# First expert pair: tokens picked from SBUF rows by one-hot products, gather of pair 0 and the constant products around it dropped

**Profiler page.** One profiled execution on the slowest core, in us unless ns is written; L12 is line 12 of the kernel. 1 busy time (PEld: TensorE's weight loads), 2 busy tenths in 40 slices (PEclk: granted clock), 3 DMA queues, 4 the chain that ended last, 5 costly groups with the idle time before them and its releaser, 6 DMA issues. The chain is left out here.

```text
span 1865.2 us, 22641 instructions
## 1 busy us (share of the span) xinstructions
PE 1758.0 (94%) x8550; PEld 1066.3 (57%) x8550; DVE 732.4 (39%) x1549; ACT 384.4 (21%) x659; POOL 87.0 (5%) x103
## 2 busy tenths in 40 slices
PE   6999999999889989999999999999999899999997
PEld 3666666756556744433366666676665576543334
DVE  2163155766333333321144333566563242432214
ACT  1023021224321031111121131222441201211112
POOL 0000000000000001111000000000110000111110
PEclk9999989999999999999989999989999999899998
DMA  8656443242676948999945664224447673599994
GB/s 325 210 195 236 170 114 118 83 171 78 190 246 246 375 159 345 425 420 425 379 156 213 215 203 147 88 87 140 145 142 232 230 294 167 185 418 423 423 421 158
DMA packets 116077, 438.13 MB, mean 235 GB/s; under 512 B 19450, under 2 KB 60698, under 8 KB 88706
## 3 DMA queue, kind: packets, MB, share of 16 engines
q1 hardware_dynamic: 94786, 413.28, 59.3%
q10 hardware_dynamic: 12256, 13.19, 2.1%
q0 software_dynamic: 8928, 10.22, 1.6%
HBM read 428.53 MB, written 30.41 MB: 246 GB/s over the span
## 5 line engine op out<-in xcount | busy, mean ns | idle before, releaser
L395 PE MATMUL ps<-s_proj_and_h,w_in_tiles 128*128 128x320 f32 x1280 | 350.6, 434 | 1.6 <-DVE s_proj_and_h L241 1.5
L395 PEld LDWEIGHTS ps<-s_proj_and_h,w_in_tiles 128*128 128x128 f32 x1280 | 241.2, 190 | 116.1 <-issue 14.7
L187 PE MATMUL ps<-s_proj_and_h,w_in_tiles 128*128 128x320 f32 x960 | 289.0, 450 | 9.0 <-PEq L1460 6.7
L187 PEld LDWEIGHTS ps<-s_proj_and_h,w_in_tiles 128*128 128x128 f32 x960 | 183.7, 197 | 90.3 <-issue 26.2
L2334 PE MATMUL ps<-s_proj_and_h,t_ex_xf 128*64 128x512 f32 x1024 | 226.0, 594 | 3.0 <-ACT t_ex_xf L2515 1.7
L2334 PEld LDWEIGHTS ps<-s_proj_and_h,t_ex_xf 128*64 128x64 f32 x1024 | 73.8, 137 | 145.2 <-issue 143.1
L1942 PE MATMUL ps<-s_proj_and_h,w_merge 128*128 128x320 f32 x512 | 139.5, 435 | 0.0
L1942 PEld LDWEIGHTS ps<-s_proj_and_h,w_merge 128*128 128x128 f32 x512 | 98.2, 192 | 41.4 <-issue 1.4
L2359 PE MATMUL ps<-w_down_slots,t_ex_hf 128*64 128x512 f32 x512 | 116.9, 598 | 2.5 <-DVE t_ex_hf L2481 1.0
L2479 DVE TENSOR_TENSOR t_ex_hid<-t_ex_hid,ps 128x256 f32<-128x256 f32 x32 | 13.5, 421 | 232.2 <-ACT t_ex_hid L2527 232.2
L211 PE MATMUL ps<-s_k_causal,s_k_ones 128*128 128x320 f32 x190 | 72.5, 530 | 7.3 <-PEq L1828 4.0
(11 more groups left out here) (486 smaller groups left out, 2010.4 us busy)
## 6 DMA issues: line engine op xcount, KB each, us to landing
s_proj_and_h<-w_gate_up SPq DMA_DIRECT2D x56, 2048.0 KB, 21.3
w_in_tiles<-w_in SPq DMA_DIRECT2D x140, 512.0 KB, 3.7
w_down_slots<-w_down SPq DMA_DIRECT2D x60, 1024.0 KB, 19.4
w_mod_panels<-w_mod SPq DMA_DIRECT2D x32, 1024.0 KB, 7.9
page_keys<-pages_k SPq DMA_DIRECT2D x128, 144.0 KB, 3.3
s_proj_and_h<-w_gate_up SPq DMA_DIRECT2D x16, 1024.0 KB, 18.7
w_merge<-w_branch SPq DMA_DIRECT2D x14, 1024.0 KB, 5.0
s_proj_and_h<-w_mod SPq DMA_DIRECT2D x8, 1024.0 KB, 15.9
```

The costliest lines, as they stand in the source:

```text
L187: mm = pe.matmul(K.ps[:, self.BANKS[i % 2], 0:T], self.win[:, j, k, :], K.h[:, k, :], start=(k == 0), stop=(k == KD - 1))
L395: mm = pe.matmul(K.ps[:, n % BANKS, 0:T], win[:, j, k, :], K.h[:, k, :], start=(k == 0), stop=(k == KD - 1))
```

**Starting point.**

| what | us |
|---|---|
| median of three runs (1863.51 to 1867.57) | 1863.59 |
| this profiled execution's span | 1865.2 |
| TensorE busy (share) | 1758.0 (94%) |
| VectorE, ScalarE, GpSimd busy | 732.4, 384.4, 87.0 |
| expert gate/up products (L2334, 1024 instructions, both layers) | 226.0 |
| first layer: last ScalarE instruction of the router stage ends | 696.48 |
| first layer: products of lists 0 and 1 (L2314, 24 instructions), start and duration | 700.27, 4.41 |
| the same in the second layer | 1604.08, 3.75 |
| second layer: constant products (L211) that end the router stage, start and duration | 1598.25, 3.97 |

**Task.**

```python
def hier_moe(h, lp):
    xf = h.reshape(bsz * T, D)
    g_prob = softmax(xf @ lp['moe_w_grp'] + lp['moe_b_grp']);  g_top, g_idx = top_k(g_prob, 1)
    e_prob = softmax(the chosen group's 8 of (xf @ lp['moe_w_rt'] + lp['moe_b_rt']));  e_top, e_idx = top_k(e_prob, 2)
    combine = one_hot(expert_id) weighted by g_top * e_top / sum(e_top)
    hid = silu(einsum('nd,edf->nef', xf, lp['moe_w_gate'])) * einsum('nd,edf->nef', xf, lp['moe_w_up'])
    return einsum('nef,ne,efd->nd', hid, combine, lp['moe_w_down'])
```

**Modification.** The gather of pair 0 goes. In its place TensorE multiplies the router's rows in SBUF with the one-hot tile of the first four experts (its first two experts are pair 0): for each of 8 chunks of 128 features three accumulating products over the 320 tokens, straight into the layout that `xf` is copied from. These stand ahead of the list products. The four constant products at the end of the router stage and the five behind the list products go. VectorE copies `xf` ahead of making the lists. The gather of pair 1 waits until the rows in SBUF have been read. For a pass after the first (there is none with these inputs) the rows are loaded back from DRAM, behind a branch on SyncE and TensorE. Semaphores of the attention stages are cleared at the start of the merge stage and used again.

```diff
@@ router_stage, TensorE
             mm.then_inc(s("rt_counts"), 1)
-            keep_warm(K, pe, 0, 4)
@@ experts_stage, SyncE
             with sp.If(turn > 0):
+                for r, (t0, n) in enumerate(REG):
+                    sp.dma_start(R.hT[0:n, r, :], K.d["h_rows"][t0:t0 + n]).then_inc(s("tokens_back"), 16)
@@ experts_stage, GpSimd
             pool.wait_ge(s("lists_ready"), 1)
-            gather(0)
+            pool.wait_ge(s("x_turned1"), 1)
             gather(1)
@@ experts_stage, TensorE
+            def pick_x(half):
+                for k in range(4):
+                    c0 = (4 * half + k) * P
+                    for r, (_, n) in enumerate(REG):
+                        mm = pe.matmul(K.ps[:, X + half, k * P:(k + 1) * P], R.hT[0:n, r, c0:c0 + P],
+                                       pick[0:n, 0, r, 0:2].rearrange("p e c -> p (e c)"), start=(r == 0), stop=(r == 2))
+                mm.then_inc(s(f"x_turned{half}"), 1)
+            with pe.If(turn > 0):
+                pe.wait_ge(s("tokens_back"), 48)
+            pe.wait_ge(s("pick_ready"), 1)
+            for half in range(2):
+                pick_x(half)
             list_slots(0)
             list_slots(1)
-            keep_warm(K, pe, DN + 1, 5)
-            for half in range(2):
-                turn_x(0, half)
@@ experts_stage, VectorE
             choose(0)
             choose(1)
+            copy_x(0)
             lists(0)
             lists(1)
-            copy_x(0)
@@ merge_stage, SyncE
+            K.retire(sp, ATTENTION_ONLY)
@@ build
                     merge_stage(K, l, wb, R)
+                    spare.extend(retired)
```

More of the change, by code:

```diff
@@ L1861 @@
 MERGE_SLOTS = 4
+ATTENTION_ONLY = ("krope_ready", "mla_normed", "mla_sq", "mla_root", "krope_turned", "ckv_tm", "ckv_tm_copied", "v_done",
+                  "q_head_done", "q_rope_read", "q_abs_done", "q_nope_copied", "k_nope_done", "k_nope_copied")
 def open_gates(K, n):
@@ L2287, in _ @@
             for b in range(2):
-                pool.wait_ge(K.lsem(f"x_loaded{b}"), ALL)
+                pool.wait_ge(K.lsem(f"x_loaded{b}"), ALL - 16 * (1 - b))
                 pool.wait_ge(K.lsem(f"y_stored{b}"), ALL - 16 * b)
@@ L2298, in turn_x @@
                 if half == 0:
-                    pe.wait_ge(K.lsem(f"x_loaded{p % 2}"), 16 * (p // 2 + 1))
-                if p:
-                    pe.wait_ge(s(f"xf_ready{half}"), p)
+                    pe.wait_ge(K.lsem(f"x_loaded{p % 2}"), 16 * ((p + 1) // 2))
+                pe.wait_ge(s(f"xf_ready{half}"), p)
                 for k in range(4):
@@ L2643, in build, with retire @@
             "x_loaded0", "x_loaded1", "y_stored0", "y_stored1", "h_stored", "n1_sum")}
+        spare, retired = [], []
         def sem(name):
             if name not in phase_sems:
-                phase_sems[name] = phase[0].enter_context(nc.semaphore(name))
+                phase_sems[name] = spare.pop() if spare else phase[0].enter_context(nc.semaphore(name))
             return phase_sems[name]
+        def retire(sp, names):
+            gone = [phase_sems.pop(name) for name in names]
+            for run in runs(gone):
+                sp.sem_clear(run)
+            retired.extend(gone)
         def end_phase(layer_too):
@@ L2657, in end_phase @@
             phase_sems.clear()
+            spare.clear()
+            retired.clear()
             phase[0].close()
@@ L2660, in end_phase @@
             K.vc, K.ac = Chain(sem("dve_step")), Chain(sem("act_step"))
-        K.sem, K.lsem = sem, layer_sems.get
+        K.sem, K.lsem, K.retire = sem, layer_sems.get, retire
         K.tile = lambda name, shape, dt=F32, **where: nc.sbuf_tensor(f"{name}_{K.layer}", shape, dt, **where)
```

**After the run.** New time over old: 1.0082, so slower.

The changed kernel took 1879.07 us (median of 4 runs, 1877.18 to 1881.50) against 1863.55 us before. The ratio is 1.0082, 95% interval [1.0056, 1.0108]: slower by 0.8%, where 0.2% faster was forecast.

What follows compares the result with a forecast made beforehand. A serial chain from VectorE's pick to the first expert product was taken to bound the kernel where the change acts. Terms 3.9 + 5.1 - 4.8 = 4.2 us won gave 1859.4 us, between 1854.5 and 1865.0.

Steps and rivals of the forecast that it cites:

- The barrier comes earlier without the constants ahead of it: 3.9 us won.: End of router stage: removing the constant products that hold up the barrier gives 1.7 us in layer one, 2.2 in two.
- 48 pick instructions at 0.122 us, 5.9 us.: Added products on TensorE: 24 products are 48 instructions of 128 columns, priced from a like form (7.8 us for 64).
- Some 5 us per layer at 1.2 GHz, 2.4 us lost.: Picks on TensorE after a longer rest: about 0.24 us each at 1.2 GHz, 4.8 us lost over both layers.
- Chain from the first pick to the first expert product 8.7 us.: Behind the barrier: picks 5.9 us plus list products 2.8 us, against 11.8 and 10.7 before; 5.1 us won together.
- The constants were free, for nothing useful lay in their stretch.: Ahead of the experts: granted clock was 0.63 while constant products ran, and nothing useful lay in that stretch.
- The strongest way to the other side: all picks at 1.2 GHz and a low clock into the gate/up products, 7 us a layer.: Picks to first expert products: narrow list products keep the clock low, ending at 1868.5 us; slower had chance 0.08.
- The late gather of the second pair has room.: Experts stage: the gather of pair 1 starts later but has 7 us of expert products to hide in.

**Why the prediction was wrong.**

**The main cause.** The 24 products that pick the first pair's rows ("the picks") took 15.06 us in each layer where 5.9 were forecast. They ran at a granted clock of 0.50 (1.2 GHz) from end to end, and their order changes between 128 and 64 rows 15 times a layer, at 0.30 us a change at that clock. The clock stayed down behind them: the list products took 5.28 us, and the first gate/up products 10.1 and 9.4 us instead of 7.1. From the first row transposition of the router stage to the first SiLU ("the stretch") this made 19.9 us more, both layers together. With the loops over chunks and token blocks exchanged, which leaves 3 changes, 16.8 of the 19.9 us were gone and the kernel took 0.9989 [0.9966, 1.0013] of the time of the one before. With the first order kept and eight constant products ahead of the picks, four of them directly ahead, these took 8.42 us at a granted clock of 1.00, and 13.3 of the 19.9 us were gone. The constant products that the change took away are the lesser part: with all nine put back in their old places the picks still took 14.3 and 14.8 us, and the kernel 1891.58 us.

**Step by step.**

- *The barrier comes earlier without the constants ahead of it: 3.9 us won.* Nearly right: 1.55 and 1.85 us, 3.4 us. Yet in the kernel before, with those four constants alone removed, nothing was won (0.9993 [0.9972, 1.0014]), because the lists then ran at 1.2 GHz (5.28 instead of 4.41 and 3.75 us).
- *48 pick instructions at 0.122 us, 5.9 us.* Mis-sized at either clock. With the clock held at 2.4 GHz they took 8.42 us, 2.5 us a layer more. The row that gave 0.122 us is of products of the same shape that all go over 128 rows; the picks change to 64 rows and back at every chunk, and in the traces each change adds 0.19 us at 2.4 GHz. Two other orders, with the 64-row products together, took 6.10 us, which is near what the row had promised. The Trainium skill, "TensorEngine Tiling (Array Packing)", section "Key Properties", says that changing the tiling mode drains TensorE. The 0.19 us a change agree with that, if a product over 64 rows counts as such a change; no run here tells a drain from another cause.
- *Some 5 us per layer at 1.2 GHz, 2.4 us lost.* This is the step that failed by most. Between the picks at a granted clock of 0.50 and at 1.00 lie 6.6 us a layer (15.06 and 8.42), between the lists 2.4 us (5.28 and 2.84), and the gate/up products lost 3.0 and 2.3 us: 11.7 us a layer on average, five times the estimate. The 5 us had only a window of constant products behind them, 320 columns wide, with a granted clock of 0.63 and full speed behind it. The forecast thus let the clock rise while the picks ran. The picks as first ordered did not raise it in 15 us, nor did the lists in 5 us more; the gate/up products did after about 6 us in the first layer. With the 64-row picks grouped the clock rose during the picks.
- *Chain from the first pick to the first expert product 8.7 us.* It took 20.2 us in both layers: the two steps above, 2.5 us for the row changes and 9.0 us for the clock of picks and lists.
- *The constants were free, for nothing useful lay in their stretch.* Half right. They were hidden by the gather's latency, but they also paid for the clock of what followed: the kernel before without them took 1.0026 [1.0014, 1.0039] of its time.
- *The strongest way to the other side: all picks at 1.2 GHz and a low clock into the gate/up products, 7 us a layer.* This is what happened, and it was priced too low: 14.3 us a layer. The slow picks alone were 5.7 us by its own pace of 0.24 us an instruction, and they took 0.31, 3.5 us more; the slow lists (2.4 us) and gate/up products (2.7 us) do not fit into the rest of the 7 us. It got too small a chance.
- *The late gather of the second pair has room.* Right. TensorE waits for no gathered rows in the changed kernel: the second pair's transposition starts at 718.10 and 1633.55, where gate/up end. The semaphore clearing cost nothing either (0.9998 [0.9981, 1.0016]).

**What stays open.** Why the clock rises under one order of the picks and not under the other, while TensorE's rows are without a gap in both, is not shown; nor is what brings it down at the lists and the first gate/up products. The launches of one kernel scatter by up to 20 us, much of it outside the stretch, so differences below 0.2% in total are not told apart here. Why the kernel with two constants ahead of reordered picks gains 0.3% while its profiled stretch gains 0.4 us is not settled.

**What to carry to other kernels.**

Before you replace a wait by TensorE work, look at the granted clock of the instant in which the work will run and of what comes behind it, and price both at that clock; a stream that is busy throughout need not lift it. Constant products can be removed only if the kernel without them is timed as well, and they belong directly ahead of what they are for: four wide ones directly ahead of the picks moved these from 15.1 to 8.4 us, four that ended before the barrier only to 14.3 and 14.8 us. Where the last block of a sum has fewer rows than the others, do the blocks of equal rows together; here each change of the row count cost 0.19 us at 2.4 GHz and 0.30 us at 1.2 GHz.

**What the runs showed of the hardware.**

- Order alone changes the time of the same float32 products: 48 instructions over 128, 128 and 64 rows in turn took 8.42 us at 2.4 GHz; with the 64-row ones grouped, 6.10 us, whether or not products onto the same PSUM columns stood next to each other. The excess sits in the starts beside each change of the row count (205 and 213 ns instead of 112), 0.19 us a change at 2.4 GHz and 0.30 us at 1.2 GHz. Products of 512 columns paid the same 0.19 us (522 and 533 ns instead of 430).
- What the rows call busy can hold waiting: around a row change TensorE's rows are without a gap, and yet the next instruction starts up to 375 ns behind the last instead of 213.
- A TensorE that is busy without a gap can stay at 1.2 GHz: 26 us in the changed kernel's first layer, from the picks until into the gate/up products. The same picks kept 2.4 GHz for 8.4 us with four wide products directly ahead of them, and lost it within 1 us when the wide products had ended 2 us before. The Trainium skill, "TensorE: Matmul & The Clock Gate", section "What's actually happening", tells that the gate goes by how busy the engine has been recently. The trace agrees only in part: by the busy time of its rows TensorE was busy for 15.00 of 15.00 us at a clock of 0.50.
- Where the clock was up when the list products (128 weight columns loaded for 2 columns moved) began behind the picks, it fell during them or within 2 us behind them in 16 of 18 layers. With eight constants ahead of the picks the granted clock was 1.00 in the lists and 0.62 in the 4.5 us behind them. One exception is the first layer of the kernel with the loops exchanged and eight constants, where the clock stayed up and gate/up took 7.09 us. Whether the lists or the picks ahead of them bring it down was not tested apart.
